# One decoder layer on eight cores: the four query tiles are formed first, the scores follow at once, the pooling parts stand between the softmax steps, and score and value products alternate between the two key heads

## The chip, the cores and the metric

The kernel runs on all 8 NeuronCores of one Trainium2 chip. Each core runs the same program on its own data, and nothing is exchanged between the cores. The time of a run is the device time of the slowest core, in microseconds (us). The engines of a core are TensorE (PE in the profile; PEld is its weight load), VectorE (DVE), ScalarE (ACT), GpSimd (POOL) and SyncE (SP), which issues the transfers (DMA).

## The reference

One layer of a decoder, for a prompt of 1024 tokens and for 8 sequences of 8 new tokens each:

```python
u = rms_norm(x, g_pre) @ w_in + b_in          # split into q, k, v, up, ga, gp
s = q . k * HEAD_DIM**-0.5 + bias             # window of 128 keys, 8 heads, 2 key heads
m = max(max(s), sink); p = exp(s - m)
p = p / (sum(p) + exp(sink - m));  o = p . v
z = (causal mean of up over 2, 4, 8 or 16 rows - up) @ w_grp * scale
mixed = sigmoid(ga) * (o @ w_attn_up) + sigmoid(gp) * (z @ w_pool_up)
h = x + rms_norm(mixed @ w_out, g_post_mix)
y = h + rms_norm(square(relu(rms_norm(h) @ w_mlp_up)) @ w_mlp_down, g_post_mlp)
```

The model width is 1024, the query width 512 (8 heads of 64), keys and values have 128 columns each (2 heads of 64), the pooling branch 512, and the MLP 4096.

## The kernel before

**Work of a core.** A core takes 128 prompt tokens (with the 128 before them for keys and values) and one sequence of 8 new tokens. Features lie on the partitions and tokens on the free axis, so a product has a width of 136 tokens (152 for the pooling branch, 264 for keys and values). The weights come as 106 units of 128 x 1024 float32 (512 KB), in one fixed order: unit 0 keys, 1 values, 2 to 5 the four query tiles (`U_Q`), 6 to 9 the pooling branch (`U_UP`), 10 to 25 the gates (`U_G`), 26 to 33 the two up projections (`U_MIX`), 34 to 41 the output projection, 42 to 73 MLP up and 74 to 105 MLP down.

**How a weight unit passes.** SP loads the units into a ring of 12 slots. Unit n waits until unit n-12 has been read. For most units ScalarE writes a scaled float16 copy, `high(n)` (L442, tile `w_hi`), VectorE writes the float16 rest, `low(n)` (L577, tile `w_lo`; L586 for two units at once), and TensorE then makes three float16 products for each of the eight 128-row parts (L850 to L852), 24 matmuls in a unit. The units in `DIRECT` (0, 1, 2, 10, 11, 12 and 34 to 41) skip this: TensorE reads them as float32.

**The order around the change.** Each engine has its own list of instructions, written out by hand, and runs it strictly in order. The lists meet in semaphores.

- TensorE: key and value units, the four query units, three transposes of the values (L921), the first pooling unit, the scores of the 8 heads (L931; 64 rows of the array each, the lower half for heads 0 to 3 and the upper for 4 to 7), the scores of the new tokens (L938), the other three pooling units, six gate units, the transposes of the probabilities (L954), four gate units, the value products (L970), three gate units, the pooling groups (L981), three gate units, and then `U_MIX`.
- VectorE: `query(i)` scales a query tile out of PSUM (L627 to L631). `up_copy(t)` takes a pooling tile out of PSUM (L656, L657). For each half of the heads it adds the bias and takes the maximum (L667), and makes the shift of the exponential from it (L673 to L675). After the exponentials it inverts the sum (L691, L692), which raises `stat_r`.
- ScalarE: the high parts, a table load for the exponential (L465), the exponentials of each half (L477, L470), then gates (L490) with one high part after each.
- GpSimd: after `stat_r` it scales the probabilities of the 8 heads, one instruction each (L342, tile `large`), and then does the running sums of the pooling branch (L354 to L375), whose last step makes `z`. TensorE's instructions at L954 wait for the first, those at L981 for the second.

## Time and profile before

| what | value |
|---|---|
| median of 3 runs | 221.2 us (220.57 to 221.47) |
| profiled execution, its own time | 221.21 us |
| its span on the slowest core (core 4) | 219.4 us |
| spans of the 8 cores | 211.2 to 219.4 us |
| busy: PE, DVE, ACT, POOL | 190.6, 163.6, 133.9, 71.1 us |
| weights and other bytes read by a core | 58.27 MB, 270 GB/s over the span |

The span runs from the first to the last instruction of a core. The 1.8 us between it and the execution's own time lie outside the instructions. All times in rows count from the start of that core's span. The busy time of PE holds its idle moments inside the matmul pipeline too, so it is read with the count of matmuls beside it.

### The profile page before, as it was taken

Reading aid. Unit: us, or ns where it says so; the run is one execution under the profiler, and the core shown is the slowest. Engines: PE = TensorE matmul, PEld = TensorE weight load, DVE = VectorE, ACT = ScalarE, POOL = GpSimd, SP = SyncE. Lnnn points to the kernel's source line nnn. Section 1 sums busy time; section 2 is a strip of 40 time slices with the busy share of each in tenths; the row PEclk is TensorE's granted clock in tenths of the full one; section 3 lists DMA queues with packets and bytes.
Section 4 is the critical chain, followed back from the end, with each engine's and each line's share of the span. In section 5 each row is a group of like instructions: output and inputs, shape, how many; then the busy total and the mean of one; then the engine's idle time right before and its main releaser. Section 6 shows DMA issues by size and latency. Waiting matters only on the chain.

```text
span 219.4 us, 6065 instructions; the slowest of 8 cores (211.2 to 219.4 us)
## 1 busy us (share of the span) xinstructions
PE 190.6 (87%) x2587; PEld 181.4 (83%) x2587; DVE 163.6 (75%) x237; ACT 133.9 (61%) x195; POOL 71.1 (32%) x67
## 2 busy tenths in 40 slices
PE   1599817999899999899869989999999899999950
PEld 1389816799799999889859988998998899999950
DVE  0569438586888779827974799999999998674734
ACT  2744143877683895325632999898897676646510
POOL 1001300079999930006704980000000312234512
PEclk9999995599999999999997999999999999999995
DMA  6999999937999999709999857999999999997002
GB/s 130 301 345 321 329 347 344 344 138 190 282 314 315 332 335 301 243 0 331 288 286 333 302 193 252 317 288 321 334 336 343 340 347 320 288 318 300 4 0 102
DMA packets 16442, 59.54 MB, mean 271 GB/s; under 512 B 1952, under 2 KB 1952, under 8 KB 16288
## 3 DMA queue, kind: packets, MB, share of 16 engines
q1 hardware_dynamic: 16416, 59.17, 82.8%
q8 instruction: 20, 0.33, 0.7%
q14 instruction: 6, 0.05, 0.1%
HBM read 58.27 MB, written 0.89 MB: 270 GB/s over the span
## 4 chain that ended last, share of the span: by engine, by line
PE 38%; DVE 23%; POOL 13%; DMA 13%; issue 5%; SPq 3%; ACT 3%; DVEq 0%; POOLq 0%; ACTq 0%
DVE w_lo L586 16%; DMA ring<-in_weights 13%; PE ps L850 10%; PE ps L852 10%; PE ps L851 10%; POOL large L342 6%; POOL win L366 3%; PE ps L931 3%; PE ps L1015 2%; SPq L306 2%; DVE large L795 2%; ACT w_hi L442 2%; POOL ext_w L360 1%; DVE w_lo L577 1%; PE ps L859 1%
## 5 line engine op out<-in xcount | busy, mean ns | idle before, releaser
L442 ACT ACTIVATE w_hi<-ring 128x1024 f16<-128x1024 f32 (+1 forms) x64 | 90.8, 1423 | 30.3 <-DMA ring<-in_weights 23.6
L850 PE MATMUL ps<-x_own,w_hi 128*128 128x136 f16 (+1 forms) x416 | 77.7, 228 | 4.5 <-DVE x_own L765 2.0
L851 PE MATMUL ps<-x_own,w_hi 128*128 128x136 f16 (+1 forms) x416 | 77.6, 227 | 0.0
L852 PE MATMUL ps<-x_own,w_lo 128*128 128x136 f16 (+1 forms) x416 | 77.6, 227 | 0.0
L586 DVE SCALAR_TENSOR_TENSOR w_lo<-ring,w_hi 128x2048 f16<-128x2048 f32 x28 | 64.7, 2326 | 7.5 <-ACT w_hi L442 7.5
L577 DVE SCALAR_TENSOR_TENSOR w_lo<-ring,w_hi 128x1024 f16<-128x1024 f32 x36 | 46.1, 1287 | 15.4 <-ACT w_hi L442 15.2
L850 PEld LDWEIGHTS ps<-x_own,w_hi 128*128 128x128 f16 x416 | 41.7, 100 | 6.6 <-issue 2.6
L850 PE MATMUL ps<-large,w_hi 128*128 128x136 f16 x256 | 45.6, 223 | 1.1 <-DVE large L797 1.1
L852 PE MATMUL ps<-large,w_lo 128*128 128x136 f16 x256 | 45.6, 223 | 0.0
L851 PE MATMUL ps<-large,w_hi 128*128 128x136 f16 x256 | 45.6, 223 | 0.0
L851 PEld LDWEIGHTS ps<-x_own,w_hi 128*128 128x128 f16 x416 | 41.6, 100 | 0.1
L852 PEld LDWEIGHTS ps<-x_own,w_lo 128*128 128x128 f16 x416 | 41.6, 100 | 0.0
L850 PEld LDWEIGHTS ps<-large,w_hi 128*128 128x128 f16 x256 | 25.0, 98 | 1.5 <-DVE large L797 1.2
L852 PEld LDWEIGHTS ps<-large,w_lo 128*128 128x128 f16 x256 | 25.0, 98 | 0.0
L851 PEld LDWEIGHTS ps<-large,w_hi 128*128 128x128 f16 x256 | 25.0, 98 | 0.0
L342 POOL TENSOR_SCALAR large<-large,stat 128x256 f32<-128x256 f32 x8 | 13.5, 1698 | 18.8 <-DVE stat L692 18.8
L408 POOL TENSOR_TENSOR total<-sq,total 128x136 f32<-128x136 f32 x6 | 10.9, 1822 | 22.0 <-ACT sq L525 22.0
L408 POOL TENSOR_TENSOR total<-sq,eps_h 128x136 f32<-128x136 f32 x1 | 1.8, 1799 | 42.7 <-ACT sq L525 42.7
L525 ACT ACTIVATE sq<-ps 128x136 f32<-128x136 f32 x16 | 4.3, 272 | 11.5 <-PE ps L1015 5.7
L931 PE MATMUL ps<-board,q_t 64*128 64x256 f32 x16 | 5.7, 651 | 5.8 <-DVE q_s L631 5.8
L859 PE MATMUL ps<-mix,ring 128*128 128x136 f32 x80 | 10.0, 282 | 0.8 <-DVE branch L753 0.8
L859 PEld LDWEIGHTS ps<-mix,ring 128*128 128x128 f32 x80 | 9.5, 190 | 1.3 <-issue 1.3
(164 smaller groups left out, 289.5 us busy)
## 6 DMA issues: line engine op xcount, KB each, us to landing
ring<-in_weights SPq DMA_DIRECT2D x106, 512.0 KB, 9.1
x<-in_x_t SPq DMA_DIRECT2D x2, 528.0 KB, 6.2
large<-in_bias SPq DMA_DIRECT2D x1, 1024.0 KB, 14.9
out_y_t<-h SPq DMA_DIRECT2D x2, 272.0 KB, 2.2
board<-in_board SPq DMA_DIRECT2D x1, 516.0 KB, 17.6
out_board<-board SPq DMA_DIRECT2D x1, 324.0 KB, 15.5
vec<-in_vectors SPq DMA_DIRECT2D x1, 36.0 KB, 1.9
```

Source lines behind the costliest of these rows:

```text
L306: sp.dma_start(ring[:, n % SLOTS, :], I["weights"][n]).then_inc(w_in[n % SLOTS], 16)
L342: pool.tensor_scalar(prob[:, hh, :], prob[:, hh, :], stat[:, RR, hh:hh + 1], None, ALU.mult).then_inc(normed, 1)
L366: chained(pool.tensor_tensor(dst[:, t:, lo:], src[:, t:, lo:], src[:, t:, lo - half:EW - half], ALU.add))
L408: chained(pool.tensor_tensor(total[:, :], sq[:, j, 0:R], before[:, :], ALU.add))
L442: act.activation(w_hi[:, i % PAIRS:i % PAIRS + count, :], ring[:, n % SLOTS:n % SLOTS + count, :], ACT.Copy, scale=W_SCALE).then_inc(hi_r, ...
L577: dve.scalar_tensor_tensor(out=w_lo[:, i % PAIRS, :], in0=ring[:, n % SLOTS, :], scalar=W_SCALE, in1=w_hi[:, i % PAIRS, :], op0=ALU.mult, ...
L586: dve.scalar_tensor_tensor(out=w_lo[:, i:i + 2, :], in0=ring[:, q:q + 2, :], scalar=W_SCALE, in1=w_hi[:, i:i + 2, :], op0=ALU.mult, op1=AL ...
L850: pe.matmul(out, wh, ah, start=first, stop=False)
L851: pe.matmul(out, wh, al, start=False, stop=False)
L852: return pe.matmul(out, wl, ah, start=False, stop=last)
L859: mm = pe.matmul(out, slot(n, k), rhs(k), start=k == 0, stop=k == KD - 1)
L931: mm = pe.matmul(ps[:, 4 + hh // 2, (hh % 2) * 2 * WIN:(hh % 2 + 1) * 2 * WIN], q_t[lane, i, :], k_t[lane, 0:2 * P], start=True, stop=True)
```

## The change

VectorE forms all four query tiles before it makes any low part of a pooling unit. TensorE computes the scores right after the transposes of the values and only then the first pooling unit; the wait for the cached keys moves from the scores to the scores of the new tokens. The heads of the scores now alternate between the two halves of the array (0, 4, 1, 5, 2, 6, 3, 7), and the value products alternate between the two key heads (these write to the two halves of PSUM's partitions). The high and low parts and the copies of the last three pooling units stand between the softmax steps on ScalarE and VectorE, where the first gate units stood.

```diff
-AHEAD_G = 2
+HEAD_ORDER = [g * GRP + i for i in range(GRP) for g in range(KVH)]
+SCORED_AT = (1, 3, 2, 4)
...
# ScalarE
-            for n in range(U_UP + PT_ + AHEAD_G):
+            for n in range(U_UP + 2):
                 high(n)
 
             chained(act.activation(warm[:, :], eps[:, :], ACT.Exp))
-            high(U_G + AHEAD_G)
...
                 exps(GRP * half, GRP * half + GRP)
-                high(U_G + AHEAD_G + 1 + half)
+                high(U_UP + 2 + half)
...
-            for n in range(U_G + AHEAD_G + 3, U_G + LEAD):
+            for n in range(U_G, U_G + LEAD):
                 high(n)
...
# VectorE
             low(U_Q + 3)
-            query(0)
+            for i in range(QT):
+                query(i)
             low(U_UP)
-            query(1)
-            low(U_UP + 1)
-            query(2)
-            low(U_UP + 2)
-            query(3)
 
             dve.wait_ge(v_turned, 1)
...
-            low(U_UP + 3)
...
-            up_copy(0)
             dve.wait_ge(bias_in, 16)
...
-                    dve.wait_ge(scored, b + 1)
+                    dve.wait_ge(scored, SCORED_AT[b])
...
-                low(U_G + half)
-            up_copy(1)
+                low(U_UP + 1 + half)
+                up_copy(half)
...
             dve.tensor_scalar(stat_s[:, NM:NM + 1], stat_s[:, MM:MM + 1], -1.0, None, ALU.mult).then_inc(stats_s, 1)
+            low(U_UP + 3)
...
-                low(U_G + 2 + half)
+                low(U_G + half)
                 up_copy(2 + half)
...
-            for n in range(U_G + 4, U_G + G_TURN + LEAD):
+            for n in range(U_G + 2, U_G + G_TURN + LEAD):
                 low(n)
...
# TensorE
-            own_unit(U_UP, 0)
-
 
             pe.wait_ge(freed["D"], order[U_Q + QT - 1])
-            pe.wait_ge(kv_r, 3)
-            for hh in range(HEADS):
+            for hh in HEAD_ORDER:
...
+            own_unit(U_UP, 0)
             pe.wait_ge(v_turned, 2)
+            pe.wait_ge(kv_r, 3)
...
-            for hh in range(HEADS):
-                g, i = hh // GRP, hh % GRP
-                lane = slice(g * HD, (g + 1) * HD)
+            for i in range(GRP):
                 for c in range(2):
-                    pe.matmul(ps[lane, 4, i * P:(i + 1) * P], v_rows[:, c, lane], prob_t[:, hh, c, :], start=c == 0, stop=c == 1)
+                    for g in range(KVH):
+                        lane = slice(g * HD, (g + 1) * HD)
+                        pe.matmul(ps[lane, 4, i * P:(i + 1) * P], v_rows[:, c, lane], prob_t[:, g * GRP + i, c, :],
+                                  start=c == 0, stop=c == 1)
```

Calls of `low` and `high` on units 10, 11 and 12 do nothing, since these are direct. In the lists below, a row is one instruction (or several alike, with x and their count) of that engine, and the brackets name the semaphores it waits for; line numbers of the changed kernel differ by a few.

VectorE before, from the low part of unit 5 to that of unit 9 (the rows with `w_lo` are units 6, 7, 8 and 9):

```order
L577 SCALAR_TENSOR_TENSOR w_lo<-ring,w_hi 128x1024 [waits weights_high]
L630 TENSOR_SCALAR q_t<-ps,scaled 128x128 [waits unit_done]
L631 TENSOR_SCALAR q_s<-ps,scaled 128x8
L577 SCALAR_TENSOR_TENSOR w_lo<-ring,w_hi 128x1024 [waits weights_high]
L630 TENSOR_SCALAR q_t<-ps,scaled 128x128 [waits unit_done]
L631 TENSOR_SCALAR q_s<-ps,scaled 128x8
L577 SCALAR_TENSOR_TENSOR w_lo<-ring,w_hi 128x1024 [waits weights_high]
L630 TENSOR_SCALAR q_t<-ps,scaled 128x128 [waits unit_done]
L631 TENSOR_SCALAR q_s<-ps,scaled 128x8
L650 COPY board<-ps 128x2x128 [waits v_turned]
L651 COPY v_new<-ps 8x128
L577 SCALAR_TENSOR_TENSOR w_lo<-ring,w_hi 128x1024 [waits weights_high]
```

VectorE after, the same place (the one row with `w_lo` is unit 6), up to the first bias and maximum of a head:

```order
L631 TENSOR_SCALAR q_t<-ps,scaled 128x128 [waits unit_done]
L632 TENSOR_SCALAR q_s<-ps,scaled 128x8
L631 TENSOR_SCALAR q_t<-ps,scaled 128x128 [waits unit_done]
L632 TENSOR_SCALAR q_s<-ps,scaled 128x8
L631 TENSOR_SCALAR q_t<-ps,scaled 128x128 [waits unit_done]
L632 TENSOR_SCALAR q_s<-ps,scaled 128x8
L578 SCALAR_TENSOR_TENSOR w_lo<-ring,w_hi 128x1024 [waits weights_high]
L647 COPY board<-ps 128x2x128 [waits v_turned]
L648 COPY v_new<-ps 8x128
L662 ISA large,stat<-ps,large 128x256 [waits scores,bias_in]
```

The low parts of units 6, 7 and 8 no longer stand ahead of the last query tile. Those of units 7, 8 and 9, and the copy of the first pooling tile, no longer stand ahead of the first head's maximum.

VectorE before, from the end of the second half's maxima to the inverted sum of the first half (`stat` at L692), which GpSimd waits for:

```order
L656 TENSOR_SCALAR ext<-ps,vec 128x143 [waits unit_done]
L657 TENSOR_SCALAR ext<-ps,vec 128x8
L681 ISA prob_s,stat_s<-ps,board 64x136 [waits scores_sample,board_in]
L681 ISA stat_s 64x1
L684 TENSOR_TENSOR stat_s<-stat_s,vec 64x1 [waits vector_steps]
L685 TENSOR_TENSOR stat_s<-vec,stat_s 64x1 [waits vector_steps]
L686 TENSOR_SCALAR stat_s<-stat_s 64x1
L691 TENSOR_TENSOR stat<-stat 128x4 [waits exps]
L692 RECIPROCAL stat<-stat 128x4 [waits vector_steps]
```

VectorE after, the same place (the rows with `w_lo` are units 8 and 9):

```order
L578 SCALAR_TENSOR_TENSOR w_lo<-ring,w_hi 128x1024 [waits weights_high]
L652 TENSOR_SCALAR ext<-ps,vec 128x143 [waits unit_done]
L653 TENSOR_SCALAR ext<-ps,vec 128x8
L676 ISA prob_s,stat_s<-ps,board 64x136 [waits scores_sample,board_in]
L676 ISA stat_s 64x1
L679 TENSOR_TENSOR stat_s<-stat_s,vec 64x1 [waits vector_steps]
L680 TENSOR_TENSOR stat_s<-vec,stat_s 64x1 [waits vector_steps]
L681 TENSOR_SCALAR stat_s<-stat_s 64x1
L578 SCALAR_TENSOR_TENSOR w_lo<-ring,w_hi 128x1024 [waits weights_high]
L687 TENSOR_TENSOR stat<-stat 128x4 [waits exps]
L688 RECIPROCAL stat<-stat 128x4 [waits vector_steps]
```

Two low parts now stand ahead of the inverted sum, each behind a high part of ScalarE.

ScalarE before, from the high part of unit 7 to the second half's exponentials (the rows with `w_hi` are units 7, 8, 9 and 13):

```order
L442 ACTIVATE w_hi<-ring 128x1024 [waits w_in7]
L442 ACTIVATE w_hi<-ring 128x1024 [waits w_in8]
L442 ACTIVATE w_hi<-ring 128x1024 [waits w_in9]
L465 ACT_TABLE_LOAD
L465 ACTIVATE warm<-eps 128x1
L477 ACTIVATE stat<-stat 128x4 [waits stats,act_steps]
L470 ACTIVATE large,stat<-large,stat 128x256 x4
L442 ACTIVATE w_hi<-ring 128x1024 [waits w_in1]
L477 ACTIVATE stat<-stat 128x4 [waits stats]
```

ScalarE after, the same place (the rows with `w_hi` are units 7, 8 and 9):

```order
L444 ACTIVATE w_hi<-ring 128x1024 [waits w_in7]
L467 ACT_TABLE_LOAD
L467 ACTIVATE warm<-eps 128x1
L478 ACTIVATE stat<-stat 128x4 [waits stats,act_steps]
L471 ACTIVATE large,stat<-large,stat 128x256 x4
L444 ACTIVATE w_hi<-ring 128x1024 [waits w_in8]
L478 ACTIVATE stat<-stat 128x4 [waits stats]
L471 ACTIVATE large,stat<-large,stat 128x256 x4
L444 ACTIVATE w_hi<-ring 128x1024 [waits w_in9]
```

The table load comes right after unit 7's high part, and units 8 and 9 stand behind the exponentials of a half each.

## Rows read from the trace of the kernel before

**Rows 1.** The page: TensorE's clock and the transfers, 40 slices of 5.5 us

```profile
PEclk9999995599999999999997999999999999999995
DMA  6999999937999999709999857999999999997002
```

**Rows 2.** Spans and mean granted clock of two cores

```profile
core 3: 211.2 us, clock 0.992
core 4: 219.4 us, clock 0.956
```

**Rows 3.** The chain in order of time, core 4: start, us, what

```profile
34.22 5.66 PE ps L931 x16
...
73.65 1.95 PE ps L981 x16
```

**Rows 4.** VectorE's timeline, core 4: start, us, group, idle before and its releaser

```profile
31.02 1.22 DVE L577 SCALAR_TENSOR_TENSOR w_lo<-ring,w_hi 128x1024 f16<-128x1024 f32 x1 [4.51 <-ACT w_hi L442]
...
33.95 0.21 DVE L631 TENSOR_SCALAR q_s<-ps,scaled 128x8 f32<-128x8 f32 x1
34.08 0.41 DVE L650 COPY board<-ps 128x256 f32<-128x256 f32 x1
...
39.12 0.16 DVE L675 TENSOR_SCALAR stat<-stat 128x4 f32<-128x4 f32 x1
...
41.00 0.16 DVE L675 TENSOR_SCALAR stat<-stat 128x4 f32<-128x4 f32 x1
43.47 0.37 DVE L656 TENSOR_SCALAR ext<-ps,vec 128x143 f32<-128x143 f32 x1 [2.31 <-PE ps L852]
...
44.72 0.18 DVE L692 RECIPROCAL stat<-stat 128x4 f32<-128x4 f32 x1
```

**Rows 5.** ScalarE's timeline, core 4

```profile
29.93 1.06 ACT L442 ACTIVATE w_hi<-ring 128x1024 f16<-128x1024 f32 x1 [5.07 <-DMA ring<-in_weights]
...
33.51 1.28 ACT L465 ACT_TABLE_LOAD   x1
...
39.38 0.21 ACT L477 ACTIVATE stat<-stat 128x4 f32<-128x4 f32 x1 [4.38 <-DVE stat L675]
...
41.46 1.04 ACT L442 ACTIVATE w_hi<-ring 128x1024 f16<-128x1024 f32 x1
```

**Rows 6.** TensorE's timeline, core 4: the last query product

```profile
25.29 0.22 PE L852 MATMUL ps<-x_own,w_lo 128*128 128x136 f16 x1
```

**Rows 7.** Scores on core 3, TensorE's timeline of two adjoining windows

```profile
31.52 1.13 PE L931 MATMUL ps<-board,q_t 64*128 64x256 f32 x4 [3.00 <-DVE q_s L631]
...
32.28 1.24 PE L931 MATMUL ps<-board,q_t 64*128 64x256 f32 x8
```

**Rows 8.** GpSimd's timeline, core 4, then the same instructions' min/median/max ns

```profile
44.99 13.45 POOL L342 TENSOR_SCALAR large<-large,stat 128x256 f32<-128x256 f32 x8 [18.80 <-DVE stat L692]
...
72.10 1.49 POOL L375 TENSOR_TENSOR z<-mean,ext 128x30 f32<-128x30 f32 x2
...
L342 POOL TENSOR_SCALAR large<-large,stat x8: 934/1856/2131, 45.0 to 57.0; 128x256 f32<-128x256 f32 x8
```

**Rows 9.** TensorE's waits from 55 to 76 us, core 4 (total, times, longest)

```profile
PE ps L954 <- POOL large L342: 0.7, 1, 0.7
...
PEld ps L981 <- POOL z L375: 0.3, 1, 0.3
```

**Rows 10.** Stretches, core 4: us; PE PEld DVE ACT POOL busy; clock, DMA share, GB/s

```profile
40.40:46.43 6.03, 6.03 (x74) 6.03 (x73) 3.35 (x19) 6.01 (x21) 1.44 (x2) 0.78 0.87 304
46.43:56.30 9.87, 9.87 (x124) 9.85 (x121) 7.46 (x11) 7.36 (x11) 9.87 (x6) 1.00 0.66 177
59.34:73.65 14.31, 14.17 (x210) 13.58 (x209) 11.50 (x14) 8.70 (x15) 13.63 (x18) 1.00 1.00 317
65.13:69.07 3.94, 3.94 (x42) 3.65 (x41) 3.94 (x3) 1.32 (x3) 3.78 (x3) 1.00 1.03 319
```

**Rows 11.** GpSimd's timeline, core 3

```profile
38.96 13.09 POOL L342 TENSOR_SCALAR large<-large,stat 128x256 f32<-128x256 f32 x8 [12.96 <-DVE stat L692]
```

## The prediction

> **What bounds the kernel now.** I read the cores first. The slowest is core 4, 8.2 us behind core 3 with the same program [rows 2]. Then I followed the chain of work that ended last in order of time: at 34.22 us it is the scores, and at 73.65 TensorE's pooling groups [rows 3]. What stands ahead of the one, and between the two?
>
> On VectorE the low part of unit 7 waits 4.51 us for ScalarE's high part [rows 4], and that waited 5.07 us for its transfer, until 29.93 [rows 5]. The last query tile stands behind it and behind unit 8's, so it is done at 34.16 (33.95 + 0.21) [rows 4], though its last product ended at 25.51 (25.29 + 0.22) [rows 6]. So 8.7 us pass before the scores in which they lack nothing but VectorE. The scores then take 5.66 us [rows 3] at the lower of TensorE's two clocks: it had been idle since the first pooling unit, and the slices from 33 to 44 us show 0.5, that is 1.2 GHz against 2.4 [rows 1].
>
> After the scores VectorE waits 2.31 us more, for a pooling product, with the copy that stands ahead of the inverted sum [rows 4]. GpSimd has waited 18.80 us when it starts on the probabilities at 44.99. It needs 13.45 us for them, and its chain goes on without a pause to z at 73.59 (72.10 + 1.49) [rows 8]. TensorE waits for it twice: 0.7 us at the transposes, and 0.3 us of its weight loads at the pooling groups [rows 9]. So from 44.99 to 73.65 GpSimd carries the path, with TensorE hardly behind it: 14.17 us of work in the 14.31 between the transposes' end and 73.65 [rows 10]. The place to cost is GpSimd's start.
>
> Core 3 is a test of this. Its GpSimd started at 38.96 and took 13.09 us [rows 11]. From that start to the end of the span it needed 172.2 us (211.2 - 38.96), core 4 174.4 (219.4 - 44.99) [rows 2, 8]. Six us of earlier start were kept whole, and no weight transfer took them back.
>
> **The change part by part, on core 4.**
>
> *Query tiles first.* The last product is there at 25.51; scaling it takes two short instructions (0.21 us is the second [rows 4]; I take 0.5 for both). The scores can start at 26.0 instead of 34.2.
>
> *Scores.* At 26.0 TensorE comes straight from the query units at the full clock. Core 3 shows this clock and both orders: 4 records (two heads, same half of the array) in 1.13 us, and 8 records at the crossing from lower to upper half in 1.24 [rows 7]. All 16 records in alternation take 2.5 us (2 x 1.24), or 4.5 (4 x 1.13) if alternating gave nothing; I take 2.5, since the crossing is in the row. The Trainium skill states a rule here (TensorEngine Tiling, Key Properties): different tiles of the array load weights and multiply in parallel. By it, alternating halves both the scores and the value products; the two rows above agree for the scores, and no row of before shows it for the value products. By the rule or without it the sum below is the same, as both gains are hidden.
>
> *First softmax half.* VectorE makes unit 6's low part (1.22, as at 31.02) and the two value copies (0.41 and less than that; I take 0.5 for both), and is free at 27.7 [rows 4]. A half of the heads takes it 1.88 us (39.12 to 41.00) [rows 4]: done at 29.6, or at 31.2 with slow scores.
>
> *ScalarE.* Unit 7 still lands at 29.9. Its high part ends at 31.0, the table load adds 1.28 and its small instruction 0.2: 32.5. So both values for the scores are hidden here. The exponentials of a half take 2.08 us (39.38 to 41.46), a high part 1.04 [rows 5]: half one to 34.6, unit 8 to 35.6, half two to 37.7, unit 9 to 38.7. VectorE meanwhile makes unit 7's low part (32.2), the first pooling copy (0.5) and the second half (34.6), ahead of the 35.6 at which ScalarE wants it.
>
> *What the change adds.* The low part of unit 9 now stands ahead of the inverted sum: 1.2 us after ScalarE's 38.7, so 39.9. The first half's exponentials were done at 34.6, so this order costs 5.3 us of what it could have gained; it is in the sum. Behind that wait are queued the inverted sum, and GpSimd behind it. Sum and reciprocal with the hand-over take 0.4 us: GpSimd starts at 40.3 instead of 44.99, **4.7 us earlier**.
>
> *GpSimd's 13.45 us.* One of the 8 instructions takes 0.93 us at least and 2.13 at most [rows 8], so the whole lies between 7.5 and 17.0. The long ones run while VectorE makes low parts. The direct gate units start about 1.1 us behind GpSimd's start (39.9 + 1.5 for the last pooling product), before it was 1.44 (46.43 to 44.99 [rows 8, 10]), so the same low parts lie beside it, and I keep 13.45.
>
> *TensorE's own path.* Last pooling unit to 41.5, six gate units 9.87 us [rows 10]: 51.4. GpSimd ends the probabilities at 53.75, so TensorE now waits over 2 us at the transposes instead of 0.7. These end at 54.65 (0.9 behind GpSimd, as 59.34 to 58.44 before [rows 8, 10]). Then 14.17 us less the gain of the value products: at most half of the 3.94 us of their stretch [rows 10], at least nothing. It arrives at 66.8 to 68.8, and z is there at 68.9 (53.75 + 15.15). The faster value products are costed at nothing: the wait for z hides them. Were it gone, they would be worth up to 2.0.
>
> *Transfers.* SP issues no new instruction, but unit 19, 20 and 21 wait for the low parts of units 7, 8 and 9, the last now at 39.9. The transfers have a share of 9 tenths or more in every slice to 44 us and a hole of 3 tenths only in the next [rows 1], so they work on a backlog then, and a later issue within it costs nothing. Unit 22 waits for the first gate unit and goes out some 5 us earlier, into that hole.
>
> *Sum.* The pooling groups start at 68.95 instead of 73.65. The rest of the span is 145.75 us (219.4 - 73.65): span 214.7, and with the 1.8 us around it **216.5 us**, against 221.21 for the profiled execution, which is the median of before to 0.01. On a core whose weights land early, ScalarE waits for the maxima at 29.6 instead: 32.7 after half one and unit 8, second half from 33.2, 36.3 after unit 9, and GpSimd starts at 37.9. That is 1.1 us before core 3's 38.96 [rows 11], so the fast cores gain little, and core 4 stays the slowest.
>
> **The rivals.**
>
> *A: the clock eats half.* Between 30 and 40 us TensorE now has three pooling units with gaps between them. If it falls to 1.2 GHz there and is back as early as before (between 40.40 and 46.43, whose mean is 0.78 [rows 10]), nothing is lost, as TensorE has 2 us to spare. If it stays low through the direct gate units, these and the last pooling unit take some 5 us more, the transposes end near 58.8 and the pooling groups start near 71.5 (58.8 + 14.2, less 1.5 of the value products' gain): 2.2 us gained, 219.0 us. The skill speaks for it (TensorE: Matmul & The Clock Gate, Part 1): activity releases the throttle, idling brings it back; by it the stretch of gaps would run at the low level. Before, the clock did fall there.
>
> *B: slower.* The same mechanism carried to the end: TensorE stays at 1.2 GHz from 40 us to the transposes. Six gate units take 19.7 us instead of 9.87, the transposes end near 65 and the groups start near 77 (3.5 us late): 224.5. The point from which it decides is a low clock past about 53 us. Against it: before, the clock was back by 46.43, 12 us after the scores began, and 1.00 from there on [rows 10].
>
> *C: the weights take it back.* Near the end the transfers are dense (9 tenths in nearly every slice after 120 us [rows 1]). If they held the end in absolute time, the 4.7 us would go into waits for weights, and the time stays at 221. Against it stands core 3, and the empty slice from 93 to 99 us [rows 1], which says that the transfers run ahead of the work there.
>
> *D: the change doesn't do what it says:* if unit 7 or 9 lands later than 30 and 37 us, ScalarE's list stands, with the exponentials behind it, and the gain falls one for one. At 3 us later, 219.5.
>
> **How the numbers follow.** Forecast 0.74 (own range 214.8 to 217.8: GpSimd's time 0.6 either way, the time from its start to the end 172.2 to 174.4 by core, 0.5 for the steps). A 0.10, D 0.04, C 0.06, B 0.06. A measurement of this kernel tells apart about 0.5% (1.1 us). Faster by over 0.5% hold the forecast, A and D: 0.88; same is C: 0.06; slower B: 0.06. The range reaches down to 214.6 and up over A, to 219.2.
>
> **What would show it.** Scores within 1 us of the last query tile, at 26, in 2.5 us; GpSimd's first instruction near 40 on core 4; a longer wait for it at the transposes (2 us) and at z; then the same tail. I am wrong if GpSimd starts after 42, if its 8 instructions take over 15 us, if TensorE no longer waits for z, or if the time from the pooling groups to the end grows past 147 us.

## The result: slower by 0.56%, and the profile after

The changed kernel takes 222.35 us (median of 5 executions, 222.25 to 222.93) against 221.47 for the kernel before in the same session (220.57 to 221.71, and one of 237.34). The ratio is 1.0056, with a 95% interval of 1.0035 to 1.0077. So it is slower, by about 1 us, where 216.5 was forecast. Its profiled execution took 222.25 us.

Some executions are in a slower state, in which part of the cores is granted less than the full clock for long stretches: the one of 237.34 us is left out of the ratio as slow, and on the chips of the experiments nearly all executions of both kernels are of this kind.

Spans and mean granted clock of three cores, after:

```profile
core 2: 220.5 us, clock 0.976
core 3: 216.8 us, clock 0.974
...
core 6: 216.2 us, clock 0.975
```

The spread over the cores shrank from 8.2 us [rows 2] to 4.3 (216.2 to 220.5). Core 3 went from 211.2 to 216.8, and the mean of the eight spans from 215.5 to 218.5: the slowest core lost 1.1 us, the mean core 3.1. The clock and the transfers in 40 slices of 5.5 us, from the page of core 2:

```profile
PEclk9999999999998599999999999999999999999996
DMA  5999999999999839609999867999999999997002
```

The low slices from 33 to 44 us are gone. A new one stands at 72 to 77 us (digit 5), where [rows 1] had the full clock.

**What went as forecast.** VectorE's timeline on core 2: the last query tile, then the low part ahead of the inverted sum, and the inverted sum.

```profile
27.96 0.22 DVE L632 TENSOR_SCALAR q_s<-ps,scaled 128x8 f32<-128x8 f32 x1
...
38.24 1.23 DVE L578 SCALAR_TENSOR_TENSOR w_lo<-ring,w_hi 128x1024 f16<-128x1024 f32 x1 [1.00 <-ACT w_hi L444]
...
39.58 0.18 DVE L688 RECIPROCAL stat<-stat 128x4 f32<-128x4 f32 x1
```

The scores on the same core (groups of instructions: count, busy us and mean ns; then the idle time before them), and the value products in TensorE's timeline:

```profile
L924 PE MATMUL ps<-board,q_t 64*128 64x256 f32 x16 | 2.0, 389 | 0.2 <-DVE q_s L632 0.2
```

```profile
59.82 1.97 PE L965 MATMUL ps<-large,board 128*64 128x128 f32 x32
```

Alternating heads take 2.0 us for 16 score records, where before took 5.66 at half the clock [rows 3]. The 32 value products take 1.97 us, where before took 3.33 (65.13 to 68.46 on its core 4). GpSimd starts at 39.85, where [rows 8] had 44.99 and [rows 11] 38.96. Over the eight cores its start now lies between 38.71 and 40.24, before between 38.96 and 44.99; in the mean it is 2.5 us earlier (39.3 against 41.8).

**What did not.** GpSimd's timeline on core 2, first the probabilities, then its last steps up to z:

```profile
39.85 13.28 POOL L344 TENSOR_SCALAR large<-large,stat 128x256 f32<-128x256 f32 x8 [13.81 <-DVE stat L688]
...
64.51 0.84 POOL L372 TENSOR_TENSOR z<-win,ext 128x302 f32<-128x302 f32 x1
65.31 0.24 POOL L373 TENSOR_TENSOR mean<-win,board 128x30 f32<-128x30 f32 x1
65.63 1.74 POOL L372 TENSOR_TENSOR z<-win,ext 128x302 f32<-128x302 f32 x1
67.34 1.22 POOL L373 TENSOR_TENSOR mean<-win,board 128x30 f32<-128x30 f32 x1
68.63 1.32 POOL L377 TENSOR_TENSOR z<-mean,ext 128x30 f32<-128x30 f32 x2
```

The same steps of before on core 4, ahead of the last one in [rows 8]:

```profile
69.82 0.83 POOL L370 TENSOR_TENSOR z<-win,ext 128x302 f32<-128x302 f32 x1
70.61 0.31 POOL L371 TENSOR_TENSOR mean<-win,board 128x30 f32<-128x30 f32 x1
70.99 0.83 POOL L370 TENSOR_TENSOR z<-win,ext 128x302 f32<-128x302 f32 x1
71.78 0.24 POOL L371 TENSOR_TENSOR mean<-win,board 128x30 f32<-128x30 f32 x1
```

One step grew from 0.83 to 1.74 us and the next from 0.24 to 1.22. VectorE's timeline on the same core shows what lies beside them, low parts of weights:

```profile
65.47 1.23 DVE L578 SCALAR_TENSOR_TENSOR w_lo<-ring,w_hi 128x1024 f16<-128x1024 f32 x1
66.89 2.75 DVE L578 SCALAR_TENSOR_TENSOR w_lo<-ring,w_hi 128x1024 f16<-128x1024 f32 x2 [0.19 <-ACT w_hi L444]
```

Both grown steps begin while a low part is running. The same holds in all 20 traces of this case (before, after and the 18 runs below), for the step with 302 columns, which each core makes twice:

```
when the step begins                       steps   its time, us
a low part of VectorE is running            103    1.68 to 5.21
none is running, one begins inside it        30    0.82 to 0.84 (28), 1.92 (2)
no low part beside it                       187    0.82 to 0.84
```

From GpSimd's first instruction to z it is 30.1 us on all eight cores, where before it was 28.22 to 28.61 on six and 29.45 and 29.46 on two. TensorE's waits between 26 and 125 us on core 2 (total, times, longest), two of them:

```profile
PE ps L977 <- POOL z L377: 3.1, 1, 3.1
...
PE ps L949 <- POOL large L344: 0.7, 1, 0.7
```

It still waits 0.7 us at the transposes, and now 3.1 for z. Stretches of core 2 (us; busy PE, PEld, DVE, ACT, POOL; clock, DMA share, GB/s): the wait, from the pooling groups to the first up projection, to the first product of the output projection, to the landing of unit 49's weights, to the end.

```profile
66.92:70.01 3.09, 0.00 (x1) 0.00 (x1) 2.72 (x2) 1.32 (x2) 3.01 (x5) 0.96 1.03 358
70.01:79.18 9.17, 9.17 (x88) 9.17 (x89) 2.38 (x5) 3.70 (x8) 2.81 (x4) 0.64 0.70 230
79.18:91.44 12.26, 11.53 (x196) 11.38 (x193) 10.89 (x22) 7.52 (x10) 0.00 (x0) 1.00 0.84 240
91.44:107.46 16.02, 14.70 (x121) 14.20 (x122) 9.62 (x13) 6.55 (x12) 5.96 (x5) 1.00 0.54 179
107.46:220.50 113.04, 97.75 (x1590) 95.10 (x1588) 90.79 (x92) 72.90 (x89) 29.90 (x22) 0.98 0.82 265
```

The same stretches of before, core 4, behind its start of the groups at 73.65:

```profile
73.65:79.71 6.06, 6.06 (x88) 6.06 (x89) 4.86 (x7) 4.91 (x10) 4.82 (x4) 1.00 1.01 344
79.71:91.97 12.26, 11.53 (x196) 11.38 (x193) 10.88 (x22) 7.86 (x10) 0.00 (x0) 1.00 0.93 303
91.97:106.66 14.69, 13.86 (x113) 13.36 (x114) 8.98 (x13) 6.21 (x11) 5.31 (x5) 1.00 0.53 169
106.66:219.40 112.74, 99.93 (x1597) 97.58 (x1595) 90.66 (x92) 73.01 (x89) 29.01 (x22) 0.96 0.81 267
```

The stretch to compare is the second of the first list with the first of the other: the same 88 products take 9.17 us instead of 6.06. TensorE was idle for 3.09 us ahead of them; the granted clock fell to 0.5 (1.2 GHz) at 69.8 and came back at 76.6. All eight cores show it, each for 6.8 us. The next stretch is equal, the one behind it 1.33 longer, the last 0.30. So the groups start 3.64 us earlier (73.65 - 70.01), 3.11 go to the low clock, 1.33 and 0.30 behind the output projection, and the span is 1.1 longer: -3.64 + 3.11 + 1.33 + 0.30 = 1.10. This sets the slowest core of after against the slowest of before, which started its groups last of all. In the mean of the eight cores the groups start only 1.1 us earlier (69.5 against 70.6) and the first up projection 2.1 us later (78.7 against 76.6).

### The profile page after: what moved, and what is told of

Same layout as the page of the kernel before. It is cut to its first block, busy times and chain, and to the rows that moved or that the text cites. A ratio compares the mean times of both kernels' runs of the same rounds, so it can differ in the third digit from the quotient of the medians.

```text
span 220.5 us, 6065 instructions; the slowest of 8 cores (216.2 to 220.5 us)
## 1 busy us (share of the span) xinstructions
PE 186.6 (85%) x2587; PEld 178.0 (81%) x2587; DVE 164.9 (75%) x237; ACT 133.5 (61%) x195; POOL 72.1 (33%) x67
## 4 chain that ended last, share of the span: by engine, by line
DVE 28%; PE 25%; DMA 19%; POOL 14%; ACT 6%; issue 5%; SPq 0%; DVEq 0%; ACTq 0%; POOLq 0%
DVE w_lo L587 19%; DMA ring<-in_weights 16%; POOL large L344 6%; PE ps L846 5%; PE ps L848 4%; PE ps L847 4%; PE ps L895 4%; ACT w_hi L444 4%; DMA x<-in_x_t 3%; POOL win L368 3%; PE ps L1011 2%; DVE large L791 2%; PE ps L886 2%; PE ps L855 2%; PE ps L977 2%
## 5 line engine op out<-in xcount | busy, mean ns | idle before, releaser
L846 PE MATMUL ps<-x_own,w_hi 128*128 128x136 f16 (+1 forms) x416 | 76.8, 226 | 8.3 <-DVE w_lo L578 3.8
L847 PE MATMUL ps<-x_own,w_hi 128*128 128x136 f16 (+1 forms) x416 | 76.7, 225 | 0.0
L848 PE MATMUL ps<-x_own,w_lo 128*128 128x136 f16 (+1 forms) x416 | 76.6, 225 | 0.0
L578 DVE SCALAR_TENSOR_TENSOR w_lo<-ring,w_hi 128x1024 f16<-128x1024 f32 x36 | 45.9, 1290 | 10.2 <-ACT w_hi L444 10.1
L410 POOL TENSOR_TENSOR total<-sq,total 128x136 f32<-128x136 f32 x6 | 12.5, 2087 | 21.7 <-ACT sq L526 21.7
L491 ACT ACTIVATE gate<-ps,vec 128x136 f32<-128x136 f32 x16 | 6.0, 374 | 8.2 <-PE ps L848 4.9
L886 PE MATMUL ps<-large,ones 128*128 128x264 f32 x8 | 4.0, 682 | 7.8 <-DVE large L605 7.8
```

Source lines behind the costliest of these rows:

```text
L410: chained(pool.tensor_tensor(total[:, :], sq[:, j, 0:R], before[:, :], ALU.add))
L578: dve.scalar_tensor_tensor(out=w_lo[:, i % PAIRS, :], in0=ring[:, n % SLOTS, :], scalar=W_SCALE, in1=w_hi[:, i % PAIRS, :], op0=ALU.mult, ...
L846: pe.matmul(out, wh, ah, start=first, stop=False)
L847: pe.matmul(out, wh, al, start=False, stop=False)
L848: return pe.matmul(out, wl, ah, start=False, stop=last)
L886: mm = pe.matmul(ps[:, 3, 0:XW], ones[:, :], sq_sum[:, i, :], start=i == 0, stop=i == KD // 2 - 1)
```

## The experiments

**Wait theory.** The faster value products bring TensorE to z sooner, let VectorE's low parts meet GpSimd's last steps, and the longer idle time lowers the clock behind z. **Rival.** The weights hold the end where it is, so what is gained or lost before the output projection does not matter.

In all 18 runs cores were granted 0.81 of the full clock for long stretches. The medians lie at 227 to 233 us, and the 218.5 to 224 us that E1 to E4 had expected could not be met. So times are compared within one chip only, intervals are resampled from all executions there and hold for that chip alone, and the cause is read from the traces of cores at the full clock. On chip A no changed kernel ran.

Medians in us, with lowest and highest execution:

```
chip  before                E-runs on the same chip
A     229.89 (226.8-233.2)  E1 value order back 230.31   E2 filler 232.66         E3 two gates 230.38    E4 value order alone 230.30
B     228.36 (225.1-232.0)  E5 changed 232.72            E6 inverse early 227.25  E7 two gates 228.13    E8 value order back 229.40
C     233.07 (230.4-239.8)  E9 changed 230.86            E10 inverse early 229.94 E11 inv. in before 232.07  E12 value alone 231.37
D     229.19 (226.4-233.2)  E13 changed 229.28           E14 inverse early 227.08 E15 value alone 228.33
E     229.31 (227.9-236.8)  E16 changed 228.67           E17 inverse early 227.01 E18 value order back 228.49
```

**E1, E8, E18: the changed kernel with the value products in the old order.**

```diff
-            for i in range(GRP):
+            for hh in range(HEADS):
+                g, i = hh // GRP, hh % GRP
+                lane = slice(g * HD, (g + 1) * HD)
                 for c in range(2):
-                    for g in range(KVH):
-                        lane = slice(g * HD, (g + 1) * HD)
-                        pe.matmul(... prob_t[:, g * GRP + i, c, :], ...)
+                    pe.matmul(... prob_t[:, hh, c, :], ...)
```

E1: 

> The changed kernel with the value products in the old order (all of key head 0, then all of key head 1). Theory T (the wait for z costs the clock): alternating made the value products 1.7 us shorter, TensorE waits 3.1 us for z instead of 0.1, its clock falls to 1.2 GHz and the pooling groups and the next gate units take 3 us more. Here the products take 3.9 us again; the wait for z is 0 to 1 us, the clock stays at full, the groups take 1.95 us, and the up projections start near 76.5 instead of 78.2 to 79.2. Time 219 to 220.5 us, under the 222.35 of the changed kernel. GpSimd's last steps before z are no longer met by low parts and are 1 to 1.8 us shorter. Rival R (weights): the later stages are set by the weights that all cores ask for at the same moment; then the up projections start earlier all the same, but the end stays near 222.

E8: 

> The changed kernel with the value products in the old order, beside the changed kernel on one chip. Theory T: the wait for z is under 1 us, no low clock there, up projections 2 to 3 us earlier than in the changed kernel, and 1.5 to 3 us under it in time, though each value product is slower. Rival R (weights): the same as the changed kernel within 0.5 us. Rival that the alternation is simply a gain: slower than the changed kernel by 1 us or more.

E18: 

> The changed kernel with the value products in the order of the kernel before. Wait theory: z about 0.1 to 0.3 us behind TensorE's last product instead of 3.1, no fall to 0.5 at the groups, first up projection some 3 us earlier than in the changed kernel, and the time 0.5 to 1.5% under the changed kernel's. Rival (weights): within 0.5% of the changed kernel.

E1's GpSimd on core 4, its last steps, and then the stretch behind the groups:

```profile
65.36 0.83 POOL L372 TENSOR_TENSOR z<-win,ext 128x302 f32<-128x302 f32 x1
66.15 0.30 POOL L373 TENSOR_TENSOR mean<-win,board 128x30 f32<-128x30 f32 x1
66.53 0.83 POOL L372 TENSOR_TENSOR z<-win,ext 128x302 f32<-128x302 f32 x1
67.31 0.25 POOL L373 TENSOR_TENSOR mean<-win,board 128x30 f32<-128x30 f32 x1
67.64 1.50 POOL L377 TENSOR_TENSOR z<-mean,ext 128x30 f32<-128x30 f32 x2
```

```profile
69.19:75.25 6.06, 6.06 (x88) 6.06 (x89) 4.85 (x7) 4.92 (x10) 4.81 (x4) 1.00 0.94 305
```

The short steps are back (0.83 and 0.25), GpSimd's start to z is 28.86 to 28.93 us on cores 4 to 7 instead of 30.10, TensorE's idle time ahead of the groups is 0.15 us, and the 88 products take 6.06 at the full clock. In none of the three runs does a core fall to 0.5 there. One edit takes away both losses. In time, E1 is level with the kernel before on its chip (1.002, interval 0.996 to 1.006). E8 is 1.4% under the changed kernel beside it (ratio 0.986, interval 0.981 to 0.990), E18 0.1% (0.999, 0.991 to 1.003), which the wait theory missed. Its trace has the 6.06, and the first up projections of its cores 4 to 7 at 74.8 to 76.9 where E16 has 79.1 to 80.3; but the slowest cores of both runs are among those below the full clock for most of the span.

**E2: the changed kernel with filler products ahead of the wait for z.**

```diff
             gate_units(G_PV, G_POOL)
+            keep_warm(46)
             pe.wait_ge(z_r, 4)
```

> The changed kernel with 46 float16 filler matmuls of 128 columns (about 0.06 us each, 2.7 us) on TensorE between the last gate unit before the pooling groups and the wait for z; nothing else is moved, and z comes at the same time. Theory T: the clock stays at full, the groups take 1.95 us and not 3.58, the gate unit behind them 1.4 and not 2.7; the up projections start 3 us earlier and the time is 219.3 to 220.3 us. Rival R (weights): the same at the up projections, but the end stays near 222. A third, that the groups are slow for another reason than the clock (operands in use by GpSimd): the groups still take 3.5 us and nothing changes.

TensorE's wait for z on core 4, and the stretch behind it:

```profile
PE ps L978 <- POOL z L377: 0.5, 1, 0.5
```

```profile
71.11:77.17 6.06, 6.06 (x89) 6.06 (x89) 2.38 (x5) 3.71 (x8) 2.82 (x4) 1.00 0.85 303
```

This splits the two losses. With TensorE kept busy the clock stays at 1.00 and the products take 6.06, though GpSimd makes the same steps beside them; so it was the clock that made them slow, and not operands in use by GpSimd. But z still comes 30.6 us behind GpSimd's start on core 4 (40.46 to 71.05), as the value products still alternate. In time it is the slowest of chip A, 2.35 us over E1. Cores 4 to 7 start the up projections 1.5 us later than E1's in the mean (76.6 against 75.1); that is the later z. On cores 0 to 3 the filler itself stands in the path: it ends at 70.6 to 72.5, over 1 us behind z (68.1 to 71.3). So a filler saves the clock, but neither the later z nor, on a core that comes late to z, its own length. How it compares with the changed kernel in time is not shown, as none ran on this chip.

**E3, E7: two more gate units between the value products and z (`G_POOL` 15 instead of 13).**

```diff
-G_TURN, G_PV, G_POOL = 6, 10, 13
+G_TURN, G_PV, G_POOL = 6, 10, 15
```

E3: 

> The changed kernel with two more gate units ahead of the pooling groups (G_POOL 15 instead of 13), on all engines. Theory T: useful work of 2.85 us stands where TensorE waited 3.1; the wait shrinks to 0.3 us, the clock stays at full, and both the wait and the slow stretch are gained: up projections near 75.5 to 76.5, that is 3 us earlier than with the changed kernel; time 218.5 to 220 us. As nothing but the place of two gate units differs from the filler, it should not be slower than that. Rival R (weights): end near 222.

E7: 

> The changed kernel with two gate units more ahead of the pooling groups, beside the changed kernel on one chip. Theory T: no low clock behind the wait for z, up projections 3 us earlier than in the changed kernel, time 2 to 3 us under it (0.5 to 1% under the kernel before). Rival R (weights): the same as the changed kernel within 0.5 us.

Core 5 of E3, from the groups to the first up projection, with two gate units fewer behind them:

```profile
70.66:74.63 3.97, 3.39 (x41) 3.24 (x42) 3.72 (x6) 2.81 (x8) 3.97 (x3) 1.00 0.94 326
```

The wait is filled with work that has to be done anyway. No core falls to 0.5, and the up projections start at 74.63 on this core. E3 is level with the kernel before on chip A (1.002, 0.997 to 1.008), and 1.0% under the filler of E2. E7 is 2.0% under the changed kernel (0.980, 0.974 to 0.984) and level with the one before (0.999, 0.989 to 1.004).

**E4, E12, E15: the kernel before with the alternating value products alone** (the edit of E1 the other way round, in the kernel before).

E4: 

> The kernel before, with only the value products in alternation. Theory T: they take 2.0 us instead of 3.5, and TensorE arrives at the wait for z 1.7 us early; it waits that long, and low parts now meet GpSimd's last steps, so z comes up to 1.8 us later than before. The gain is nothing, and the clock falls on the cores where the wait is over 2 or 3 us: time 221.5 to 224 against 221.3. Rival: the alternation is harmless or worth its 1.7 us, then 219.7 to 221.3, and the loss of the changed kernel comes from the reordering of the softmax.

E12: 

> The kernel before with the alternating value products alone. Wait theory: value products take 1.0 us less and TensorE waits that much longer for z; on cores where this wait passes 1.3 us the clock falls to 0.5 and the up projections start 0.6 to 2 us later than in the kernel before; on the others nothing changes. Time 0 to 1% over the kernel before. Rival (an idle TensorE costs nothing while z is awaited): within 0.3% of the kernel before, and no core with a fall at the groups.

E15: 

> The kernel before with alternating value products alone. Wait theory: on cores at the full clock with a wait for z over 1.3 us a fall to 0.5 of the clock and 7.6 to 9.3 us from first group to first up projection (6.06 without); time 0 to 1% over the kernel before. Rival (an idle TensorE before z is free): within 0.3%.

Three cores with the same wait at the same clock: core 6 of E15, then core 4 and core 7 of E4, each the wait and the stretch behind it.

```profile
65.51:68.60 3.09, 0.00 (x1) 0.00 (x1) 2.72 (x2) 1.32 (x2) 3.01 (x5) 0.96 0.97 310
68.60:77.79 9.19, 9.19 (x89) 9.19 (x90) 2.39 (x5) 3.71 (x8) 2.81 (x4) 0.64 0.82 295
```

```profile
69.55:72.65 3.10, 0.01 (x2) 0.01 (x1) 2.73 (x2) 1.32 (x2) 3.02 (x5) 1.00 1.04 338
72.65:80.33 7.68, 7.68 (x89) 7.68 (x89) 2.38 (x5) 3.71 (x8) 2.81 (x4) 0.78 0.58 196
```

```profile
68.86:71.95 3.09, 0.00 (x0) 0.00 (x0) 2.72 (x2) 1.32 (x2) 3.01 (x5) 1.00 1.04 337
71.95:78.02 6.07, 6.07 (x89) 6.07 (x90) 2.38 (x5) 3.71 (x8) 2.82 (x4) 1.00 0.79 291
```

The first fell for 6.8 us, the second for 3.4, the third not at all. The edit that I had costed at nothing brings the wait and the fall by itself, in the old order of all else, and z 30.1 to 30.9 us behind GpSimd's start on the cores that wait 3.1 us. Its whole times (0.2% over, 0.7% and 0.4% under before) are within the scatter.

**E5, E9, E13, E16: the changed kernel unedited,** as the measure for the runs beside it.

E5: 

> The changed kernel once more, unedited, as the measure for its neighbours on the same chip. All theories: 0.3 to 0.8% slower than the kernel before; TensorE waits 3 us for z, runs at 1.2 GHz right behind that wait, and the pooling groups take about 3.6 us.

E9: 

> The changed kernel unedited, as the measure for the three beside it. Both theories: slower than the kernel before on the same chip, by 0.5 to 2% (0.56% and 1.9% in the two comparisons so far). The wait theory expects, on the cores where TensorE waits over 2 us for z, the granted clock at 0.5 for some 6.8 us from about 69 us on, and 7.7 to 9.3 us from the first pooling group to the first up projection where a core without the fall takes 6.06.

E13: 

> The changed kernel unedited, once more the measure for the two beside it. Wait theory: on every core that runs at the full granted clock up to 66 us, TensorE waits over 2 us for z, the clock falls to 0.5 behind it, and the groups take over 7.6 us to the first up projection. Both theories: time 0.3 to 2% over the kernel before.

E16: 

> The changed kernel unedited. Both theories: 0.3 to 2% over the kernel before. In its trace, cores that reach z at the full clock with about 3.1 us of waiting fall to 0.5 and take 7.7 or 9.0 to 9.3 us from first group to first up projection.

They came out at +1.9, -0.9, 0.0 and -0.3% against before on the same chip: the first as expected, the others not. So these chips do not repeat the 0.56% of the result. E9 shows one reason. There TensorE worked at 0.81 of the clock for most of the span, also on core 4:

```profile
56.00:70.37 14.37, 14.37 (x203) 14.06 (x201) 11.64 (x14) 8.61 (x14) 13.75 (x16) 0.81 1.00 330
70.37:77.49 7.12, 7.12 (x92) 7.12 (x90) 5.29 (x8) 5.13 (x10) 0.55 (x1) 0.81 0.79 263
```

It comes to the groups late itself (z 67.06, groups 70.37), nothing is waited for, and there is no fall. That the early query tiles are then a gain would fit the time; it is not shown by itself. On cores at the full clock that wait 3.1 us the fall is there in E5, E13 and E16.

**All traces together.** The idle time of TensorE ahead of the groups on every core that was at the full clock there, of the 20 traces, comes in three sizes (two of the 30 had 0.81 in the wait itself); on all other cores it is 0.1 us at most, and none falls to 0.5 in that place:

```
idle ahead of the groups   cores   fell to 0.5 behind it   groups to first up projection, us
0.14 to 0.61 us            34      0                       6.06 to 6.14 (3.97 to 4.32 with two gate units less)
1.45 to 1.57 us             9      3                       6.06 or 7.68 to 9.32
3.09 to 3.80 us            30      29                      7.68 to 9.35, and 6.06 on the one
```

The expectations of E12 and E15 had the clock fall wherever the wait passes 1.3 us. That is not borne out: six of the nine waits of 1.45 to 1.57 us had no fall behind them. The two cores of before with such a wait, 2 and 5, are among the six.

**E6, E10, E14, E17: the changed order with both inverses ahead of the low parts,** which the prediction had priced at 5.3 us of what the order could have gained. `invert(half)` is the wait for the exponentials, the sum and the reciprocal of one half, made into a function.

```diff
+                if half:
+                    invert(0)
                 low(U_UP + 1 + half)
                 up_copy(half)
...
             dve.tensor_scalar(stat_s[:, NM:NM + 1], stat_s[:, MM:MM + 1], -1.0, None, ALU.mult).then_inc(stats_s, 1)
+            invert(1)
             low(U_UP + 3)
-
             for half in range(2):
-                (wait for the exponentials, sum, reciprocal)
                 low(U_G + half)
```

E6: 

> The changed kernel with VectorE's two inverted sums moved up: the first half's right behind the second half's maxima (ahead of unit 8's low part), the second half's ahead of unit 9's low part. GpSimd starts near 35.5 us instead of 39.9. Theory T (the loss is TensorE's wait for z and the low clock behind it): z is ready before TensorE arrives, so no wait and no low clock; the pooling groups start near 66.2 instead of 70, the up projections near 72.5 instead of 79; time 215 to 218 us, that is 1.5 to 2.5% under the kernel before. Rival R (weights asked for by all cores at once hold the end): up projections earlier by the same 6 us, but the time is 220 to 222.

E10: 

> The changed order, with the inverse of the first half's sums right behind the second half's maxima and that of the second half behind the scores of the new positions, both ahead of the low parts. Wait theory: GpSimd starts at 34.6 to 37.2, z is ready before TensorE is, no fall of the granted clock at the groups, the first up projection some 3 us earlier than in the changed kernel; the time is 1 to 2.5% under the changed kernel's and 0 to 1% under that of the kernel before. Rival (the weights hold the end where it is): within 0.5% of the changed kernel.

E14: 

> The changed order with both inverses ahead of the low parts. Wait theory, on cores at the full clock: no wait for z over 0.5 us, 6.06 us from the first group to the first up projection, output projection 2 to 4 us ahead of the changed kernel's, and the time 1 to 2.5% under the changed kernel's. Rival (the weights give it back behind the output projection): output projection earlier by as much, the down projection's last unit not, and the time within 0.5% of the changed kernel.

E17: 

> The changed order with both inverses early. Wait theory: 1 to 2.5% under the changed kernel and 0.3 to 1.5% under the kernel before; no core waits for z, none falls to 0.5 at the groups. Rival (weights): within 0.5% of the changed kernel.

GpSimd's start and its last step for z on core 6 of E17, and the stretch behind the groups:

```profile
35.44 11.59 POOL L344 TENSOR_SCALAR large<-large,stat 128x256 f32<-128x256 f32 x8 [10.14 <-DVE stat L660]
...
64.95 0.46 POOL L377 TENSOR_TENSOR z<-mean,ext 128x30 f32<-128x30 f32 x2
```

```profile
67.31:73.32 6.01, 6.01 (x92) 6.01 (x90) 5.51 (x7) 5.12 (x11) 3.96 (x3) 1.00 0.98 329
```

z is ready at 65.41 and TensorE comes at 67.31: it bounds itself now. On all 32 cores of the four runs it never waits for z and does not fall there. Against the changed kernel on the same chip the ratios are 0.977 (0.973 to 0.980), 0.996 (0.989 to 1.004), 0.990 (0.987 to 0.996) and 0.993 (0.985 to 0.998); against the kernel before 0.5, 1.3, 0.9 and 1.0% less. The wait theory had asked for 1 to 2.5% under the changed kernel: E10 and E17 gained less than that, and E10's interval reaches 1. In the profiles of E9 and E10 all cores were at 0.81 ahead of the groups, so there was no wait to take away. E6's order is the only version under both kernels on all four chips on which it ran; how much it gains where no core is slowed down is not shown. The rival does not stand against it: over the eight cores of a trace the output projection starts 2.9, 3.0 and 3.4 us earlier than in the changed kernel (E6 to E5, E14 to E13, E17 to E16), and the end comes 1.8, 4.0 and 3.3 us earlier in the mean. E10 starts it no earlier than E9 (92.0 and 91.9), and its end is 0.3 us earlier. In these profiles the end follows the output projection, so the weights do not hold it where it is.

**E11: the kernel before with early inverses alone.**

> The kernel before with the same edit alone: the two inverses ahead of the low parts that stood before them; its query, score and value orders are kept. If GpSimd's start is what the end waits for, its first instruction moves from 39 to 45 us down by 2 us or more, the pooling groups by as much until TensorE is late itself, and the time falls by 0.5 to 1.5%. If the weights hold the end, the time stays within 0.5% of the kernel before. Between this and the run beside it stands what the early query tiles and alternating products are still worth once GpSimd is not waited for: both theories allow 0 to 1%.

232.07 against 233.07 (ratio 0.996 by medians of all executions, 0.992 to 1.005): this does not tell the theories apart. Its cores at the full clock (0, 1, 6, 7) still sat at 0.5 for 6.8 to 10.2 us after 30 us, with slow scores in the old order, and their first up projections come at 75.5 to 77.5, where E17 has 73.3 to 74.3 on cores 4 to 7. This points to the early query tiles and alternating scores as worth about 3 us once z is not waited for (76.6 against 73.7 in the mean); as it is read across chips, it is not shown.

**Behind the output projection.** The 1.33 us of the slowest core has no experiment of its own. Over the four pairs of cores (0 and 1, 2 and 3, ...) in 20 traces, sorted by how far apart the two start the output projection, the mean time from that start to the landing of unit 49's weights is as follows (each core's times count from the start of its own span, so the table takes the two spans of a pair as begun together, which the profiles do not show):

```
apart, us      pairs   the first   the later one
under 0.8      25      15.18       16.24
0.8 to 1.6     20      14.07       16.51
1.6 to 2.5     16      13.83       15.50
over 2.5       19      14.01       14.74
```

Pairs in step take longer, and so they do among the 24 pairs that were at the full clock there (14.91 and 16.18 us when under 0.8 apart, 13.37 and 14.29 when over 2.5). Before, they were 1.6, 5.8, 2.9 and 4.0 us apart; after, 0.5, 1.0, 0.1 and 1.5, as all cores now start GpSimd within 1.5 us of each other. On core 2, 16.02 us is the later one's 16.51; on core 4 of before, 14.69 is the 14.74. It is a correlation: no run set the distance by itself. The Trainium skill (HBM Reference, Specifications (TRN2)) has the two cores of a pair share the bandwidth of their memory; the table fits that, and shows no more.

## Why the prediction was wrong

- **Query tiles, scores, ScalarE's list: right.** The last tile is 2 us later than said (28.18 on core 2, since its last query product itself ends 2 us later than the one of [rows 6]); scores 2.0 for 2.5 us. GpSimd's start came at 39.85 for 40.3, its 8 instructions took 13.28 for 13.45. The 5.14 us against core 4 of before were gained there. But the hit at 40.3 has luck in it: it was worked out for weights as late as on core 4 of before, where unit 7's high part starts at 29.93. After, it starts at 26.6 to 27.5 on all eight cores (before, at 26.6 to 28.2 on the other seven), and ScalarE then waits for the maxima. ScalarE's timeline on core 2 of after:

```profile
27.19 1.06 ACT L444 ACTIVATE w_hi<-ring 128x1024 f16<-128x1024 f32 x1 [2.22 <-DMA ring<-in_weights]
...
31.77 0.20 ACT L478 ACTIVATE stat<-stat 128x4 f32<-128x4 f32 x1 [2.01 <-DVE stat L670]
```

  That is the prediction's case of a core whose weights land early, for which it gave 37.9. The query tiles, 2 us late, brought it to 39.85. So the late weights of one profile, and not the order alone, had made up part of the 4.7 us.
- **The failed step: "The faster value products are costed at nothing: the wait for z hides them."** The arrival at z was right (66.92, said 66.8 to 68.8), and the value products gave 1.36 us (3.33 to 1.97). But a wait of TensorE is not a free place. It idled 3.09 us, the clock went to half, and the 88 products behind it took 9.17 us instead of 6.06. E1 takes this away with that one edit, E2 with filler, E4, E12 and E15 bring it into the kernel before. I had looked for the clock between 30 and 50 us (rivals A and B) and called the idle time before z "to spare". The Trainium skill (TensorE: Matmul & The Clock Gate, Part 1) has idling bring the throttle back. By the table above the traces agree with it at z: 29 of 30 cores fell behind 3.1 to 3.8 us of idle time, none of 34 behind 0.6 or less. I had held this only against the gaps at 30 to 40 us.
- **z's 15.15 us behind the probabilities: mis-sized by 1.67.** It took 16.82 (53.13 to 69.95). I kept GpSimd's last steps at their old durations, but the faster value products also move TensorE's units, and with them VectorE's low parts, onto these steps. E1 has them short again. How VectorE's parts move with TensorE's units was read from the order of the lists and the timelines; that a low part already running stretches the step is in the table of 320 steps. So z came at 69.95 and not at 68.9, and the one edit cost both.
- **"TensorE now waits over 2 us at the transposes": wrong, 0.7.** Nothing hung on it but the claim of slack, on which rival A's "nothing is lost" rests. (Another loose reading: the transfers were not at 9 tenths in every slice to 44 us, the first has 6 [rows 1]; nothing hung on that.)
- **"The rest of the span is 145.75 us": wrong, 150.5** (3.11 of the clock, 1.33 and 0.30 behind). Core 3 was taken as proof that an earlier start is kept whole. It was a core ahead of its partner by 5.8 us at the output projection; the change brings all cores to nearly the same point, so no core gets that any more. This part, the 1.33 and 0.30, is argued from the pairs and not shown.
- **Sum.** 214.7 forecast, + 1.05 later z, + 3.11 clock, + 1.33 and 0.30 behind = 220.5, the measured span. Of the rivals, B had the sign and the mechanism and the wrong place: a low clock, not from 40 us to the transposes, but behind z. C (weights hold the end) does not fit E6, E14 and E17, though the 1.33 us may be a small share of it. D did not occur: the weights landed early.

## What to carry to other kernels

Shortening an engine's work ahead of a wait that ends at the same time is not free on TensorE: look at how long it will idle there, and for a wait of about 3 us, as here, price the products behind it at half the clock for some microseconds (3.1 us lost here). Put real work into the wait (E3, E7) or bring the awaited chain forward (E6), rather than filler (E2). And when an engine's work moves by a microsecond, follow what it paces: here its units pull VectorE's low parts onto GpSimd's last steps. And a start that is late on one core of one profile is a thin basis for what an order gains: look at the mean of the cores too.

## What was not expected of the hardware

- The same wait of 3.09 us at the full clock was followed by 6.8 us at half, 3.4 us at half, or nothing (E15, E4), and one of 1.45 to 1.57 us by nothing on six cores, by 3.4 us at half on two (core 1 of E13 and of E16), and by 6.8 us on core 5 of E5, whose 88 products took 9.32 us:

```profile
69.88:71.44 1.56, 0.00 (x0) 0.00 (x0) 1.36 (x2) 1.32 (x2) 1.56 (x3) 1.00 0.95 336
71.44:80.76 9.32, 9.32 (x89) 9.32 (x90) 3.44 (x6) 3.71 (x8) 3.82 (x4) 0.63 0.62 200
```

- TensorE's idle time ahead of the groups comes in steps of about 1.5 us (0.15, 1.56, 3.09), as a step of GpSimd either begins while a low part of VectorE is running (0.83 becomes 1.74, 0.24 becomes 1.22) or does not; a low part that begins inside the step leaves it as it is in 28 of 30 cases. The low part at 65.47 kept its 1.23 us meanwhile. The Trainium skill (SBUF — State Buffer, Who interferes with whom) has a VectorE instruction with two inputs from that memory block a GpSimd instruction that reads it, or be blocked by it, and not slow it in proportion. The traces fit this, without proving it: the low part reads `ring` and `w_hi`, its last 1.07 us lay beside the step that began at 65.63, and that step grew by 0.91.
- 32 value products that alternate between the halves of the array took 1.97 us, 3.33 when all of one half came first, at the same clock (E15 and E1).
